# Early rounding of the next weights' first blocks, diagonal products on VectorE, and the last gate product among the sparse scores

**Profile.** How to read it: one execution, slowest core, us unless ns; L and a number is a source line. 1 busy time by engine, 2 the same in 40 slices (tenths; PEclk the granted TensorE clock), 3 DMA queues, 4 the chain that set the end, 5 groups by cost and what they waited for, 6 DMA issues and landing times. The chain is left out here.

```text
span 1063.4 us, 16603 instructions; the slowest of 8 cores (1054.8 to 1063.4 us)
## 1 busy us (share of the span) xinstructions
PE 975.9 (92%) x6500; PEld 829.3 (78%) x6500; DVE 588.1 (55%) x1178; ACT 457.9 (43%) x968; POOL 94.9 (9%) x176
## 2 busy tenths in 40 slices
PE   4899989997999999899998999999888788999997
PEld 3557779996899888797555778889568766899995
DVE  4433357546203673523885467556789975325585
ACT  6322533357412244633573224231578734343474
POOL 2000030000000300010301221210000000002220
PEclk9899989998999999999998999999999987999999
DMA  9902000012020000222903110044210234598750
GB/s 284 345 15 80 1 1 1 2 71 88 1 80 1 1 1 1 81 80 59 313 2 70 53 41 23 20 159 172 115 49 32 80 131 187 176 339 308 290 218 20
DMA packets 13892, 106.05 MB, mean 100 GB/s; under 512 B 3371, under 2 KB 4443, under 8 KB 7799
## 3 DMA queue, kind: packets, MB, share of 16 engines
q1 hardware_dynamic: 10838, 102.59, 27.6%
q10 hardware_dynamic: 2912, 2.38, 0.7%
q0 software_dynamic: 64, 0.02, 0.0%
HBM read 103.29 MB, written 0.64 MB: 98 GB/s over the span
## 5 line engine op out<-in xcount | busy, mean ns | idle before, releaser
L328 PE MATMUL banks<-chunk_hi,h_hi_at 128*128 128x256 f32 (+1 forms) x384 | 118.2, 308 | 3.6 <-DVE chunk_lo L437 2.6
L329 PE MATMUL banks<-chunk_lo,h_hi_at 128*128 128x256 f32 (+1 forms) x384 | 116.4, 303 | 0.0
L330 PE MATMUL banks<-chunk_hi,h_lo 128*128 128x256 f32 (+1 forms) x384 | 116.2, 303 | 0.0
L328 PE MATMUL banks<-h_hi_at,chunk_hi 128*128 128x512 f32 x224 | 92.2, 412 | 5.3 <-DVE chunk_lo L437 4.6
L329 PE MATMUL banks<-h_lo,chunk_hi 128*128 128x512 f32 x224 | 89.2, 398 | 0.0
L330 PE MATMUL banks<-h_hi_at,chunk_lo 128*128 128x512 f32 x224 | 89.0, 397 | 0.0
L328 PEld LDWEIGHTS banks<-chunk_hi,h_hi_at 128*128 128x128 f32 x384 | 74.4, 194 | 8.2 <-issue 3.0
L3141 PE MATMUL banks<-ffn_inT,weights_at 128*128 128x130 f32 x704 | 79.1, 274 | 0.0
L3141 PEld LDWEIGHTS banks<-ffn_inT,weights_at 128*128 128x128 f32 x704 | 78.9, 190 | 0.0
L329 PEld LDWEIGHTS banks<-chunk_lo,h_hi_at 128*128 128x128 f32 x384 | 74.5, 194 | 2.5
L330 PEld LDWEIGHTS banks<-chunk_hi,h_lo 128*128 128x128 f32 x384 | 74.4, 194 | 2.5
(11 more groups left out here) (538 smaller groups left out, 2115.4 us busy)
## 6 DMA issues: line engine op xcount, KB each, us to landing
weights_at<-in_chunk_up SPq DMA_DIRECT2D x11, 2048.0 KB, 9.6
weights_at<-in_chunk_out SPq DMA_DIRECT2D x4, 2048.0 KB, 16.8
weights_at<-in_chunk_gate SPq DMA_DIRECT2D x4, 2048.0 KB, 9.5
weights_at<-in_chunk_down SPq DMA_DIRECT2D x4, 1792.0 KB, 8.4
ada_weights<-in_chunk_modulation SPq DMA_DIRECT2D x3, 2048.0 KB, 38.4
x_tiles<-in_x SPq DMA_DIRECT2D x4, 1024.0 KB, 12.1
ada_gate_weights<-in_chunk_ada SPq DMA_DIRECT2D x2, 2048.0 KB, 15.6
x_ring<-in_x SPq DMA_DIRECT2D x8, 512.0 KB, 3.3
```

The lines of the kernel that those rows point to most:

```text
L328: nc.tensor.matmul(out, a_hi, b_hi, start=start, stop=False)
L329: nc.tensor.matmul(out, a_hi, b_lo, start=False, stop=False)
L330: return nc.tensor.matmul(out, a_lo, b_hi, start=False, stop=stop)
```

**Starting point.**

| | us |
|---|---|
| median of 3 runs | 1067.27 (1064.37 to 1074.2) |
| the profiled execution, its own time | 1065.11 |
| its span on the slowest core (core 2) | 1063.4 |
| spans of the eight cores | 1054.8 to 1063.4 |
| TensorE (PE) busy | 975.9, 92% of the span |
| VectorE (DVE) busy | 588.1, 55% |
| ScalarE (ACT) busy | 457.9, 43% |
| GpSimd (POOL) busy | 94.9, 9% |

**Computes.**

```python
def step(state, inp):                       # gated linear attention, in both gla and hgrn
    q_c, k_c, v_c, g_c = inp
    b_cum = jnp.cumsum(g_c, axis=2)
    decay = jnp.exp(jnp.where(causal, b_cum[:, :, :, None, :] - b_cum[:, :, None, :, :], -jnp.inf))
    scores = jnp.einsum('bhtd,bhsd,bhtsd->bhts', q_c, k_c, decay)
    ...

# the second block
_, idx = lax.top_k(iscore, topk)            # selects the keys of each query
sc = jnp.einsum('bqgrd,bqkgd->bqgrk', qg, ksel) * scale
p = jax.nn.softmax(jnp.where(valid, sc, -jnp.inf), axis=-1)
...
merged = jax.nn.sigmoid(g_a) * y_a + jax.nn.sigmoid(g_b) * y_b
```

**Modification.**

1. Each gated attention now also makes the `SplitWeights` of the next projection's chunk (`k.split_ahead`). ScalarE rounds three of its eight blocks behind its last stores of transposed outputs, and VectorE takes the remainder of one block between its last norm and its own last stores. The next stage does blocks 3 to 7 on ScalarE and 1 to 7 on VectorE. The rounded blocks lie in two pieces at other places (`next_places`).
2. The diagonal products of both gated attentions are made by VectorE, ahead of its first decay, in place of GpSimd.
3. The last gate product (number 15) moves from the end of the latent attention to behind the first pair of sparse scores, where TensorE goes on to the transposes of the halo probabilities. ScalarE stores it between two exponentials. In VectorE's order the second head's logits come after the halo's shares instead of before them, and ScalarE's scaling of the exclusions, `outside_bias(0, 2)`, comes ahead of the stores of gate 14 and of the latent output.

```diff
--- before.py
+++ after.py
@@ -387,7 +387,7 @@
 class SplitWeights:
 
 
-    def __init__(self, nc, k, n, kb, col0=0, cols=None, by_blocks=False):
+    def __init__(self, nc, k, n, kb, col0=0, cols=None, by_blocks=False, kept=False):
         self.nc, self.k, self.n, self.col0 = nc, k, n, col0
         _, _, width, at, _ = k.w.chunks[n]
         self.each = KB // len(kb) if by_blocks else KB
@@ -395,7 +395,8 @@
         self.pieces = [k.place(f"chunk{n}_hi_{col0}_{i}", [P, self.each, self.piece], a, F32R) for i, a in enumerate(kb)]
         self.hi = self.pieces[:1] if by_blocks else self.pieces
         self.lo = k.place(f"chunk{n}_lo_{col0}", [P, KB, width], at, F32R)
-        self.hi_done, self.lo_done = k.sem(f"chunk{n}_rounded_{col0}"), k.sem(f"chunk{n}_split_{col0}")
+        sem = k.kept_sem if kept else k.sem
+        self.hi_done, self.lo_done = sem(f"chunk{n}_rounded_{col0}"), sem(f"chunk{n}_split_{col0}")
         self.waited = 0
 
     def hi_block(self, i, b):
@@ -425,9 +426,9 @@
     def split_pool(self, pool):
         self.rests(pool, self.nc.gpsimd)
 
-    def rests(self, eng, unit):
+    def rests(self, eng, unit, blocks=range(KB)):
         self.k.w.wait(eng, self.n)
-        for b in range(KB):
+        for b in blocks:
             self.rest(eng, unit, b)
 
     def rest(self, eng, unit, b):
@@ -883,7 +884,7 @@
         jobs += feature_jobs(k.c_qfb, 256 + g * P, m.kT[:, g, :], "sigmoid", "act")
     jobs += token_jobs(k.c_igb, 0, 256, lambda i: m.v[:, i, :])
     jobs += token_jobs(k.c_igb, 256, 256, lambda i: m.g[:, i, :], "silu", "act")
-    split = {k.c_qfb: SplitWeights(nc, k, k.c_qfb, (144,)), k.c_igb: SplitWeights(nc, k, k.c_igb, (96, 200))}
+    split = {k.c_qfb: k.split_ahead, k.c_igb: SplitWeights(nc, k, k.c_igb, (96, 200))}
     k.split_qc = SplitWeights(nc, k, k.c_qkc, (144,), 0, 256)
     proj = Projection(nc, k, "hgrn_proj", jobs, split=split)
     vec_in, bounds, forget, exped = k.sem("hgrn_vec_in"), Steps(k, "hgrn_bounds"), k.sem("hgrn_forget"), k.sem("hgrn_bound_exp")
@@ -896,7 +897,7 @@
         @block.scalar
         def _(act):
             act.dma_start(lg, k.bound_cols).then_inc(vec_in, 16)
-            split[k.c_qfb].split_act(act)
+            split[k.c_qfb].split_act(act, blocks=range(EARLY_ROUNDED, KB))
             act.wait_ge(bounds.sem, 1)
             nc.scalar.activation(ex, tot, ACT.Exp).then_inc(exped, 1)
             run_stores_range(nc, proj, act, "act", 0, 4)
@@ -918,7 +919,7 @@
 
         @block.vector
         def _(dve):
-            split[k.c_qfb].split_dve(dve)
+            split[k.c_qfb].rests(dve, nc.vector, range(EARLY_SPLIT, KB))
             dve.wait_ge(vec_in, 16)
 
             bounds.mark(nc.vector.tensor_tensor(tot, lg, lg, ALU.subtract))
@@ -967,7 +968,10 @@
     return GapProjection(nc, k, "stick_qk", jobs, [0, 1] * 4, KB // 2, [k.split_qc.settled(), k.split_kc], plan)
 
 
-def stage_gated_attention(nc, k, m, first_block, gap_work, next_chunk, late_split=None):
+EARLY_ROUNDED, EARLY_SPLIT = 3, 1
+
+
+def stage_gated_attention(nc, k, m, first_block, gap_work, next_chunk, next_places, late_split=None):
 
     dv, nm = m.dv, m.name
     p = k.place
@@ -1008,6 +1012,7 @@
         return bank(out_banks[g][i // 2]), c, c + (hh * dv if dv < P else 0)
 
     gap = gap_work(nc, k)
+    ahead = k.split_ahead = SplitWeights(nc, k, next_chunk, next_places, by_blocks=True, kept=True)
     pair = lambda g: slice(2 * g * dv, (2 * g + 2) * dv)
     stat = lambda a, g, lo, hi: a[:, 16 * g + 2 * lo:16 * g + 2 * hi]
     with nc.Block() as block:
@@ -1018,8 +1023,6 @@
         @block.gpsimd
         def _(pool):
             pool.memset(QZ[:, :, :, :], 0.0).then_inc(blank, 1)
-            for g in range(2):
-                pool.tensor_tensor(qk[:, g, :], Q[:, g, :], K[:, g, :], ALU.mult).then_inc(prod, 1)
             for g in range(2):
                 pool.memset(ST[:, g, :, :, :], 0.0).then_inc(cleared, 1)
 
@@ -1120,6 +1123,9 @@
             store_turned(0, 0)
             store_turned(0, 1)
             store_turned(1, 0)
+            act.wait_ge(o_mm, 4)
+            act.wait_ge(gap.done, gap.jobs_until(SLOTS + 1))
+            ahead.split_act(act, blocks=range(EARLY_ROUNDED))
 
         @block.tensor
         def _(pe):
@@ -1294,6 +1300,8 @@
             for hh in range(2):
                 for rows in range(2):
                     V.memset(own[64 * rows:64 * rows + 64, hh:hh + 1], float(hh == rows)).then_inc(zeroed, 1)
+            for g in range(2):
+                V.tensor_tensor(qk[:, g, :], Q[:, g, :], K[:, g, :], ALU.mult).then_inc(prod, 1)
             for s in range(SLOTS + 2):
                 carry(s)
                 if s in (1, 2):
@@ -1307,6 +1315,7 @@
             for g in range(2):
                 for part in norm_parts[g]:
                     norm(part)
+            ahead.rests(dve, V, range(EARLY_SPLIT))
             for fb in range(nob):
                 dve.wait_ge(turned, nob * 3 + fb + 1)
                 V.tensor_scalar(k.oT[first_block + nob + fb][:, 512:1024], bank(out_banks[1][2 * fb + 1]), gain, None, ALU.mult).then_inc(t_st_dve, 1)
@@ -1325,7 +1334,7 @@
     jobs = token_jobs(k.c_vgc, 0, 256, lambda i: raw[:, i, :])
     for g in range(2):
         jobs += feature_jobs(k.c_vgc, 256 + g * P, k.sb_gT[g], "silu", "act")
-    split = {k.c_vgc: SplitWeights(nc, k, k.c_vgc, (136,))}
+    split = {k.c_vgc: k.split_ahead}
     k.split_out = [SplitWeights(nc, k, k.c_out[0], (184, 168), by_blocks=True)]
     proj = Projection(nc, k, "stick_proj", jobs, split=split)
     blank, moved, stepped = k.sem("stick_first_row_zeroed"), k.sem("stick_values_moved"), k.sem("stick_steps")
@@ -1356,7 +1365,7 @@
 
         @block.scalar
         def _(act):
-            split[k.c_vgc].split_act(act)
+            split[k.c_vgc].split_act(act, blocks=range(EARLY_ROUNDED, KB))
             run_stores_range(nc, proj, act, "act", 0, 8)
             k.split_out[0].split_act(act)
             run_stores_range(nc, proj, act, "act", 8, len(jobs))
@@ -1374,7 +1383,7 @@
 
         @block.vector
         def _(dve):
-            split[k.c_vgc].split_dve(dve)
+            split[k.c_vgc].rests(dve, nc.vector, range(EARLY_SPLIT, KB))
             run_stores_range(nc, proj, dve, "dve", 0, 8)
             k.split_out[0].split_dve(dve)
             dve.wait_ge(blank, 1)
@@ -2475,6 +2484,7 @@
 
     att = Attention(nc, k, "latent", products, values, k.pen, float(np.float32(96 ** -0.5)))
     k.select_bias, k.latent_logit, k.latent_out_stored, k.select_gate_stored = biased, att.logit, out_st, st
+    k.select_gate_product = mm
     N, STEPS = att.N, 2 + len(OWN_SHIFTS)
     LAST = STEPS - 1
 
@@ -2551,12 +2561,11 @@
                     context(n // 4 - 1)
         gates(9)
         context(2)
+        outside_bias(0, 2)
         gates(10)
         act.wait_ge(out_mm, 1)
         nc.scalar.activation(k.obT[:, :, own_t], k.banks[:, 4, :].rearrange("p (b t) -> p b t", t=P), ACT.Copy).then_inc(out_st, 1)
         nc.scalar.activation(k.obT[:, :, halo_t], k.banks[:, 5, 0:8].rearrange("p (b t) -> p b t", t=HALO), ACT.Copy).then_inc(out_st, 1)
-        gates(11)
-        outside_bias(0, 2)
 
     def on_tensor(pe):
         def gates(group):
@@ -2792,6 +2800,9 @@
         act.wait_ge(halo["logits"], 1)
         nc.scalar.activation(E16[:, :], L16[:, :], ACT.Exp, scale=-1.0, bias=low[0:16, 8:9], accum_out=tot[0:16, 8:9]).then_inc(halo["probs"], 1)
         exped(0)
+        last = len(GATE_GROUPS)
+        act.wait_ge(k.select_gate_product, last)
+        nc.scalar.activation(k.gates[:, 15, :], k.banks[:, 7, 0:OWN], ACT.Copy).then_inc(k.select_gate_stored, 1)
         exped(1)
         act.wait_ge(halo["turned"], 1)
         nc.scalar.activation(ET16[:, :, :], k.banks[:, 4, 0:P].rearrange("p (j t) -> p j t", t=16), ACT.Copy).then_inc(halo["stored"], 1)
@@ -2847,6 +2858,8 @@
         ins.then_inc(halo["scores"], 1)
         pe.wait_ge(k.latent_logit, 9)
         scores_of(0)
+        pe.wait_ge(k.select_gate_stored, len(GATE_GROUPS) - 1)
+        gate_product_pe(nc, k, pe, 15, 0).then_inc(k.select_gate_product, 1)
         pe.wait_ge(halo["shares"], 1)
         for j in range(NT):
             ins = nc.tensor.transpose(k.banks[:, 4, 16 * j:16 * j + 16], E16[:, j * P:(j + 1) * P], k.ident[0:16, 0:16])
@@ -2889,11 +2902,11 @@
         V.tensor_tensor_reduce(L16[:, :], halo_scores, k.isc[0:16, 1, :], -1.0, -MASKED, ALU.add, ALU.min, low[0:16, 8:9]).then_inc(halo["logits"], 1)
         dve.wait_ge(k.select_bias, 2)
         logits(0)
-        logits(1)
         dve.wait_ge(halo["probs"], 1)
         V.reciprocal(inv[0:16, 8:9], tot[0:16, 8:9]).then_inc(halo["inverse"], 1)
         dve.wait_ge(halo["inverse"], 1)
         V.tensor_scalar(E16[:, :], E16[:, :], inv[0:16, 8:9], None, ALU.mult).then_inc(halo["shares"], 1)
+        logits(1)
         shares(0)
         shares(1)
         for h in (2, 3):
@@ -3247,8 +3260,8 @@
     k.out = views["out"]
```

(4 more changed lines are left out.)

**Predicted.** TensorE was taken to bound the kernel at 92% of the span, so only its idle time and half-clock stretches could be won. 5.4 + 1.2 + 3.3 = 9.9 us off 1067.27 gave 1057.5 us, range 1051 to 1064 us.

**Outcome.** Faster: a run takes 1.1% less time than it did.

The changed kernel took 1056.34 us (median of four runs, lowest 1055.33) against 1066.64 us of the kernel before (median of four, lowest 1064.37): ratio 0.989, 95% interval 0.9848 to 0.9932. The ratio leaves out one slow run of the changed kernel (1114.94 us), in which cores 4 to 7 were granted only 0.88 to 0.92 of the clock. It is 11.7 us faster by the ratio, which is the sum of many short stretches of TensorE.

The account below looks back on a forecast made before the run.

Parts of the forecast that it names:

- the diagonal products on VectorE: Starts of gla and hgrn: TensorE's waits for GpSimd's products go and gla's small matmuls shorten, together 5.4 us.
- the early rounding: Ends of gla and hgrn: remainder chain leaves the next stage, but VectorE's stores end later; 0.5 us and 0.7 us counted.
- the last gate moved into the hole of the sparse attention: Ahead of the halo transposes: the 2.06 us gate fills a 3.41 us hole; 3.3 us with the clock's share.
- the gla term: Start of gla: 2.0 us of waiting goes and the 32 small matmuls get 2.8 us shorter, 4.8 us.
- the hgrn term: Start of hgrn: the products bring the first decays forward, and only the 0.61 us wait goes.
- the reading of hgrn's start as undisturbed: Start of hgrn: nothing was waited for, so its 32 small matmuls take 3.88 us, against 6.72 us in gla.
- the clock behind it: Behind the sparse attention's closed hole: part of the low-clock stretch may be spared, 1 us added.
- the halo transposes start 2.3 us earlier: Sparse attention: halo chain starts about 1.1 us sooner, its shares come 1.2 us earlier in VectorE's order.
- The other side: Whole kernel: gains shrink to nothing, about 1069 us, still within 1%; the chance of within 1% was 0.53.
- later stores of VectorE and ScalarE ahead of the meeting of the engines: Ahead of the engines' meeting: added VectorE and ScalarE work costs more than the removed waits; VectorE's stores about 1.2 us later.
- a clock that falls at the same places anyway: Whole kernel: the clock falls where it did before, helping shrink the gains to nothing, about 1069 us.
- a later load of weights: Behind the last gate: later release of its weight buffer delays the following loads, helping shrink the gains to nothing.

**Why the sum came out right, and which of its terms did not.**

The prediction was 1057.5 us for a kernel that took 1056.34 us, against 1066.64 us before (ratio 0.989, 0.9848 to 0.9932). Its terms were 5.4 us for the diagonal products on VectorE, 1.2 us for the early rounding at the ends of the two gated attentions, and 3.3 us for the last gate moved into the hole of the sparse attention. Each part was also run alone: 0.9929 (7.6 us), 0.9998 (0.2 us) and 0.9939 (6.5 us). The total held in part by luck: two terms were too small, one was too large, and the parts together gave 2.6 us less than the 14.3 us that they gave one by one. A change within 1% was held a little likelier (0.53) than a gain of over 1% (0.44), and the interval covers both.

**The main cause** is two of the three parts, about equally. With the products on VectorE TensorE no longer stands idle for 2.0 us at gla's start, and with the last gate's product in the hole of the sparse attention it stands idle for 0.28 us there and not for 3.41 us. Behind both places it ran more of its unchanged work at 2.4 GHz, where it had run it at 1.2 GHz. At the starts of the two gated attentions about half of the gain is the clock: with the products on VectorE alone the time at the lower clock fell from 8.5 to 3.8 us in gla and from 3.4 to 0.9 us in hgrn (means of eight cores), which is worth 3.6 us of some 6.8 us. In the sparse attention it is over two thirds, 5.2 us of 7.5 us. The product of the three ratios is 0.9866, the whole change measured 0.989; the difference is inside the intervals.

**The products on VectorE: the gla term was right in size, the hgrn term was not.** The step said that gla wins its 2.0 us wait and 2.8 us in the small matmuls behind it. Run alone, the part takes the wait away and shortens the stretch from the first diagonal matmul to the third slot's first score from 16.6 to 17.8 us to 12.9 to 16.1 us, by 2.6 us in the mean of eight cores. Of that 2.0 us lie in the small matmuls and the rest behind them. The size depends on the clock: with none of it at 1.2 GHz the stretch is 12.9 us, with 6.8 us of it 16.1 us. With the same 6.8 us at the lower clock GpSimd's products cost only 0.5 us (16.6 against 16.1 us). For hgrn the step said that only a wait of 0.61 us goes. It won 2.7 us on six of eight cores (15.3 to 12.6 us): 1.0 us up to the first level scores, and the rest because the granted clock over the first 16 us rose from 0.89 to 1.00. The failed step is the reading of hgrn's start as undisturbed: its small matmuls, read as 3.88 us, take 3.63 us without GpSimd's products, and a half-clock stretch of 3.4 us stood behind them, in the 3.29 us that 16 level scores took (2.03 us at full clock).

**The early rounding: the local gain was as forecast, the net gain was none.** The step said 0.5 us at gla's end and 0.7 us at hgrn's, because VectorE's own last stores would end 1.2 us later and hold up the meeting of the engines. TensorE's break shrank by 0.53 and 0.82 us. At gla's end VectorE's last store ended 1.3 us later after the last transpose on six of eight cores (at hgrn's end 0.6 us later), and what ended TensorE's wait was no longer the remainder but the start of the new block, as the step had it. But run alone the part is worth nothing (0.9998, 0.9978 to 1.0017). Every core lost time again at one of two places. On four cores hgrn's start took 16.0 us where it had taken 15.3 us. On the other four the stick-breaking attention, in which nothing was changed, took 76.1 us where it had taken 74.05 us, with a granted clock of 0.83 over its first 20 us where it was 1.00; there a half-clock stretch that had stood behind the attention came to stand at its start. From gla's last transpose to the first matmul behind that attention TensorE took 345.2 us after 344.8 us. What failed is that the prediction let gains add up as if later stages kept their clock.

**The last gate: the hole was right, the clock behind it was sized at a fifth.** The step said that the halo transposes start 2.3 us earlier and added 1 us for the clock. The removed waiting came out at 2.3 us. The halo scores start 1.16 us earlier and not the gate's whole 2.06 us, since TensorE now waits 0.76 us ahead of them for ScalarE's latent output; 1.15 us come from the order of VectorE. The clock gave 5.2 us more: from the first halo scores to the last values TensorE took 41.7 us before and 35.3 us with this part alone, on each of the six cores that were not granted 0.81. Before, the granted clock over the 20 us from the first transpose was 0.66; with the part it was 1.00. With only VectorE's and ScalarE's order changed and the gate left at its old place, so that a hole of 2.27 us was left, the clock was 0.83 and the stretch 38.0 to 38.2 us on three of four cores, and 0.66 and 40.9 us on the fourth. With useless matmuls in that hole, 0.56 us of idle time was left, and the stretch was 36.5 to 36.8 us on three of six cores and 38.2 us on the others. So that a shorter idle time raises the clock behind it is shown on most cores and not on all. The gate's own product did it more surely than the useless matmuls, and why stays open.

The Trainium skill, page "TensorE: Matmul & The Clock Gate", section "What's actually happening", says that the lower clock is the default and that activity releases it. By that rule work laid into a hole can pay twice, once for its own time and once for the clock behind it, and the trace agrees on most cores, with a granted clock of 0.66, 0.83 and 1.00 for a hole of 3.41, 2.27 and 0.28 us. But the length of the hole does not settle it. In the kernel with the useless matmuls an idle time of only 0.56 us still had 6.8 us at 1.2 GHz behind it on three cores, and in the changed kernel 0.28 us had as much on four of eight. At gla's start, with the products on VectorE, the lower clock set in on three cores about 2.4 us into the 32 small matmuls of 2 columns, with no idle time ahead of them.

**The other side.** The prediction named three things that could have taken the gain away: later stores of VectorE and ScalarE ahead of the meeting of the engines, a clock that falls at the same places anyway, and a later load of weights because the last gate's buffer is freed later. VectorE's stores did end later, by up to 1.3 us, and TensorE's break shrank all the same. The clock did fall again, at hgrn's start or in the stick-breaking attention. The load behind the last gate's buffer was issued 7.5 us after the start of the halo scores instead of 0.1 us after it. No wait of TensorE for it stands in the trace.

**What the changed kernel does not keep.** Its three parts add up to 14.3 us when run alone, and 11.7 us were measured. On four cores of the changed kernel the hgrn start took 15.9 us, no less than before, and on four the sparse stretch took 38.1 us, not 35.3 us. From gla's last transpose to the first matmul behind the stick-breaking attention these first four cores took 344.7 to 346.6 us, with 28 to 32 us at the lower clock, where the kernel before took 344.4 to 345.6 us with some 24 us. Two cores took 338 us, with 14 us at the lower clock. With the products on VectorE alone the median was 342.5 us. So on four cores the early rounding and the products together lose what the products alone win at hgrn's start, and the slowest core sets the time. That this is the missing 2.6 us is likely by its size, but the intervals are too wide to show it.

**What to carry to other kernels.**

Where TensorE is over 90% busy, price a hole of a few us by the granted clock of the 20 us behind it as well as by its own length: here that second price was 5.2 us against 2.3 us. Fill it with work that has to be done anyway, and read the result on every core, since the same hole had 0 or 6.8 us at the lower clock behind it on different cores. Look at every later stage for half-clock stretches before adding up gains: 1.35 us won at two block ends were gone again by the end of the stick-breaking attention, though that attention had not been changed. And before giving GpSimd an elementwise product because it is free, look at what VectorE runs beside it.

**What was not expected of the hardware.**

VectorE's product of two SBUF operands (128x1024 f32) took 3.35 us when it started during GpSimd's product of two SBUF operands, and about 1.21 us alone or beside GpSimd's memset, in both gated attentions and on all eight cores. On core 2 it started at 152.40 us, GpSimd's product ended at 154.66 us after 2.34 us, the same as its first product took alone, and VectorE's ended 1.09 us later. That fits an instruction that was held until GpSimd's had ended and then ran at full speed. The Trainium skill, page "SBUF — State Buffer", section "SBUF: two separate sides", states this rule: the two engines share a pair of ports, which the one that starts first keeps for its whole instruction, and a VectorE instruction with two SBUF inputs meets it only against a GpSimd instruction that reads SBUF. The trace agrees in both halves, 3349 ns beside the product and 1218 ns beside the memset. In gla this cost little by itself: with as much time at the lower clock, the start took 16.6 us with GpSimd's products and 16.1 us without.

The half-clock stretches of one and the same program differ by core: in the profiled execution of the changed kernel the granted clock was 0.981 on core 0 and 0.967 on core 2, and their spans were 1037.5 and 1049.8 us.
